# A two-layer diffusion trunk on eight cores: the latents' first forward transforms put among the gate chunks, key and clear work moved, and the prompts' weight fills and late statistics reordered

## The chip, the cores and the metric

The kernel runs on all 8 cores of one Trainium2 chip. Time is the device time of one execution in microseconds (us), set by the slowest core. The even cores (0, 2, 4, 6) have the role "latents", the odd cores (1, 3, 5, 7) the role "prompts"; the cores exchange nothing.

## The reference, cut to what matters

Two layers, for latent tokens (4 sequences of 1024) and context tokens, the prompts (32 sequences of 256). Layer 0 mixes by a gated long convolution of order 2 and by differential attention, layer 1 by grouped-query attention.

```python
# every layer
x = x + gate * mixer(rms_norm(x) * (1 + scale) + shift)     # shift, scale, gate = silu(cond) @ w_mod + b_mod
# layer 0
hy_u, hy_g, q, k, v, df_g = split(h @ w_in)
z, g1, g2 = split(short_conv(hy_u), 3)
for o, g in enumerate((g1, g2)):                            # order 0, then order 1
    z = g * bidir_long_conv(z, filt[:, o, 0], filt[:, o, 1], skip[o])   # product of spectra
y_a = z * silu(hy_g)
o = diff_attention(rope(q), concat(ctx_k, rope(k)), concat(ctx_v, v), lam)
out = concat([y_a, rms_norm(o) * (1 - lam_init) * silu(df_g)]) @ w_out
# layer 1
out = (gqa_attention(rope(norm(q)), concat(ctx_k, rope(norm(k))), concat(ctx_v, v)) * silu(g)) @ w_out
```

Prompts have no rope and no cached context keys. d_model is 1024. The outputs are both y, and the new keys and values of the prompts.

## The kernel before

Each latents core computes one sequence, group `S`. Each prompts core computes two groups of four sequences, `P` and then `Q`. The program of each engine is written out by hand (functions `tensor_program`, `scalar_program`, `vector_program`, `gpsimd_program`, `sync_program`), and the engines wait for each other by named counts (`wait_ge`, `done`). An engine works strictly in the order in which its program was written. There are eight accumulator banks, `pb[0]` to `pb[7]`; `claim(b)` makes TensorE wait until the last reader of a bank is done, `bank_free` names that reader.

**Conv.** `conv(g)` goes over 16 chunks `cc` of 128 columns. A chunk is 16 matmuls of 128x512 (8 for each half `tb` of the tokens). Chunks 0 to 11 are the convolution's input: ScalarE (ACT) copies them out and scales, VectorE (DVE) adds the two other taps (result `u`), TensorE turns eight of them (`turn`) into `zT` and `g1T`. Chunks 12 to 15 are the gate: ACT makes SiLU into `sgt`, DVE multiplies (`gg`).

**Transforms of the latents.** `fft_s` runs `TURNS` for order 0 and order 1. `("F", 0, j)` is a forward block: 16 matmuls of `zT` with a table, ACT copies the odd half (`Ob`), DVE makes sum and difference (`X-`), two products with the filter's spectrum (`prod`) and `Y`. `("I", tb, j)` is an inverse block of 16 matmuls that needs `Y` of `j`; after `I, tb, 3` DVE multiplies by the gate (`z`, or `y` in order 1). Each block reads one table of 512 KB from one of three buffers `ring[n % 3]`. SyncE (SP) loads piece n when piece n - 3 has been used. After each `I, 1, j` TensorE computes one late modulation block (`late_mods`), whose weights GpSimd (POOL) loads.

**Transforms of the prompts.** `fft_p` follows `FFT_P`: inverse blocks `I`, forward blocks `F`, and eight rides `R` for each group, each of one late modulation block and one q chunk. The first forward blocks ride in conv after chunks 12 to 15 (`FIRST_F`).

**Weights.** All blocks of input weights (128 x 8 x 256) are loaded by POOL in order; fill n goes to buffer `W_BUFFER[n]` of four and waits until the block that used the buffer last has been used (`wuse`). Late modulation blocks (`mod_fill(j)`) are in the same queue of POOL, and block j waits for the matmuls of block j - 2 (prompts) or j - 3 (latents). Before the change the prompts' POOL does, for layer 0 of each group: eight conv fills (in P four of them have been made ahead), `mod_fill` 0 and 1, projection fills 0 and 1 (q), `mod_fill` 2 to 7, then projection fills 2 to 7 (k, g, k, g, v, v).

**Projection of the latents, layer 0.** DVE first clears half of each of the two padded q buffers (`qpad`, 64 x 4096 each), sets the ones of `Va`, waits for the rope tables and copies four tiles of turned cached keys; TensorE turns these four tiles (`transposes`, two banks in turn) before its first q chunk. Layer 1 starts in the same way with its own cached keys, without the clears. Its order is q, q, v eight times, then k, then gates; the v block stays in its buffer during all q chunks.

**Statistics.** `next_stats(g, l, t, ...)` on ACT computes the next layer's 1/rms of token tile t (square with sum, Ln, Exp) after the residual sum of t. In `att(P, 0)` the last two, t = 6 and 7, stand at the end of ACT's walk.

## Time and profile before

| | us |
|---|---|
| median of 3 executions | 742.12 (739.77 to 742.61) |
| profiled execution | 742.95 |
| its slowest latents core (core 4), span | 741.8 |
| its slowest prompts core (core 7), span | 741.5 |
| all latents cores (0, 2, 4, 6) | 739.4, 736.9, 741.8, 734.7 |
| all prompts cores (1, 3, 5, 7) | 736.6, 732.0, 738.7, 741.5 |
| TensorE busy, core 4 and core 7 | 629.8 and 665.1 |

A span is the time from a core's first to its last instruction. A row of the time line gives the start, the duration, engine, line and operation, out and in, and how many equal ones were merged; in brackets stands how long the engine was idle before it and what it waited for. TensorE's matmul of 128x512 starts every 0.216 us at the full granted clock and every 0.43 us at half of it.

### The profile page before, as it was taken

To read this page: it belongs to the slowest core of one execution; us is meant where nothing else is said; L and a number is where in the kernel's file an instruction comes from. 1 tells how busy PE (TensorE), PEld (TensorE's weight loads), DVE (VectorE), ACT (ScalarE), POOL (GpSimd) and SP (SyncE) were. 2 spreads that over 40 slices of the span, in tenths; PEclk is the share of its full clock that TensorE was granted. 3 is DMA by queue.
4 is the path that set the end of the run, shared out by engine and by line. 5 is a ranking of instruction groups with operands and counts; after the bars stand their busy time and mean duration, and the time that the engine had idled before them with its cause. 6 is when DMAs were issued, how large, how long until landed. Compare 5 with 4: busy or idle time off the path is not lost.

```text
span 741.5 us, 14281 instructions; the slowest of 8 cores (732.0 to 741.8 us)
## 1 busy us (share of the span) xinstructions
PE 665.1 (90%) x4780; PEld 384.2 (52%) x4780; DVE 469.9 (63%) x851; ACT 442.2 (60%) x913; POOL 112.3 (15%) x107
## 2 busy tenths in 40 slices
PE   2589998889899989999799999898979999898995
PEld 0434544556567635445575676346436544553552
DVE  4938888937278857898543788346516753570586
ACT  3837675653479565655235795796454568844552
POOL 0200100101315301001113153010034400000000
PEclk9989999999999999999999999999999999999999
DMA  7999963757410354707955103395530024383023
GB/s 257 184 169 252 209 130 57 122 108 135 113 68 2 58 86 71 130 5 119 142 115 149 72 3 58 61 175 121 132 57 1 1 36 83 85 209 162 2 100 132
DMA packets 32622, 77.29 MB, mean 104 GB/s; under 512 B 3515, under 2 KB 15676, under 8 KB 32160
## 3 DMA queue, kind: packets, MB, share of 16 engines
q0 software_dynamic: 14512, 44.83, 35.9%
q1 hardware_dynamic: 17424, 30.94, 11.7%
q8 instruction: 42, 0.69, 0.4%
q10 hardware_dynamic: 608, 0.53, 0.3%
q14 instruction: 36, 0.29, 0.1%
HBM read 100.15 MB, written 20.97 MB: 163 GB/s over the span
## 4 chain that ended last, share of the span: by engine, by line
PE 65%; ACT 12%; DVE 9%; DMA 8%; issue 5%; ACTq 1%; DVEq 0%; POOL 0%; POOLq 0%
PE pball L1120 13%; PE pball L1000 13%; PE pball L1366 12%; PE pball L1211 6%; PE pball L1256 4%; DMA sb_ring<-ev_w_in 3%; PE pball L1322 3%; ACT sb_region L2023 3%; PE pball L1243 2%; DMA sb_wbuf<-ev_w_in 2%; ACT sb_region L2026 2%; PE pball L1103 2%; PE pball L963 2%; ACT sb_region L2060 1%; PE pball L1269 1%
## 5 line engine op out<-in xcount | busy, mean ns | idle before, releaser
L2118 ACT ACTIVATE sb_region<-pball 128x1024 bf16<-128x1024 f32 x64 | 64.2, 1019 | 29.4 <-PE pball L1243 29.1
L1120 PE MATMUL pball<-sb_hT,sb_wbuf 128*128 128x512 bf16 x288 | 66.4, 380 | 1.4 <-DVE sb_gate_bc L2897 1.4
L1120 PE MATMUL pball<-sb_region,sb_wbuf 128*128 128x512 bf16 x288 | 67.1, 383 | 0.0
L1896 ACT ACTIVATE sb_ring<-sb_x 128x1024 bf16<-128x1024 f32 (+1 forms) x32 | 33.3, 1041 | 27.3 <-DVE sb_x L2919 22.1
L1366 PE MATMUL pball<-sb_wide,sb_ybuf 128*128 128x256 bf16 (+1 forms) x256 | 47.2, 327 | 1.1 <-DVE sb_ybuf L2875 0.9
L1953 ACT COPY sb_region<-pball 128x512 f32<-128x512 f32 x48 | 27.5, 583 | 31.0 <-PE pball L1000 28.2
L2045 ACT ACTIVATE sb_region<-pball 128x512 bf16<-128x512 f32 x40 | 23.4, 599 | 37.0 <-PE pball L1120 36.8
L1120 PEld LDWEIGHTS pball<-sb_hT,sb_wbuf 128*128 128x128 bf16 x288 | 27.6, 98 | 33.3 <-issue 2.7
L1120 PEld LDWEIGHTS pball<-sb_region,sb_wbuf 128*128 128x128 bf16 x288 | 27.7, 98 | 32.0 <-issue 3.6
L2435 DVE TENSOR_TENSOR sb_region<-sb_region,sb_spec 128x2048 bf16<-128x2048 bf16 x32 | 37.7, 1221 | 7.6 <-ACT sb_region L1936 6.6
L2454 DVE SCALAR_TENSOR_TENSOR sb_region<-sb_region,sb_vA 128x1024 f32<-128x1024 f32 x24 | 30.8, 1282 | 15.2 <-ACT sb_region L1959 15.2
L1322 PE MATMUL pball<-sb_region 128*128 128x130 bf16 x512 | 35.0, 220 | 1.8 <-ACT sb_region L2118 1.1
L2919 DVE TENSOR_TENSOR sb_x<-pball,sb_x 128x512 f32<-128x512 f32 x52 | 35.5, 682 | 0.6 <-PE pball L1366 0.6
L1936 ACT CAST sb_region<-pball 128x1024 bf16<-128x1024 f32 x32 | 30.7, 1026 | 4.4 <-DVE sb_region L2435 2.9
L2826 DVE RECIPROCAL sb_small<-pball 128x6 f32<-128x6 f32 x32 | 6.1, 192 | 42.4 <-PE pball L1322 42.4
L1322 PEld LDWEIGHTS pball<-sb_region 128*128 128x128 bf16 x512 | 30.7, 97 | 3.3 <-issue 2.6
L1366 PEld LDWEIGHTS pball<-sb_wide,sb_ybuf 128*128 128x128 bf16 x256 | 23.9, 98 | 15.4 <-issue 3.3
L1959 ACT ACTIVATE sb_region<-sb_region,sb_vB,sb_vA 128x1024 f32<-128x1024 f32 x24 | 29.9, 1244 | 2.2
L1000 PE MATMUL pball<-sb_region,sb_wbuf 128*128 128x512 bf16 x128 | 30.7, 398 | 0.0
L1366 PE MATMUL pball<-sb_third,sb_ybuf 128*128 128x512 bf16 x128 | 30.3, 380 | 0.0
L1366 PE MATMUL pball<-sb_spec,sb_ybuf 128*128 128x512 bf16 x128 | 30.3, 379 | 0.0
L1000 PE MATMUL pball<-sb_hT,sb_ring 128*128 128x512 bf16 x128 | 29.6, 386 | 0.0
(244 smaller groups left out, 1445.1 us busy)
## 6 DMA issues: line engine op xcount, KB each, us to landing
sb_wbuf<-ev_w_in POOLq DMA_DIRECT2D x20, 512.0 KB, 9.8
y_p<-sb_x SPq DMA_DIRECT2D x16, 512.0 KB, 3.3
sb_wbuf<-od_w_in POOLq DMA_DIRECT2D x14, 512.0 KB, 5.6
sb_ring<-ev_w_in POOLq DMA_DIRECT2D x12, 512.0 KB, 7.3
sb_x<-x_first SPq DMA_DIRECT2D x8, 512.0 KB, 11.7
sb_x<-w_mod_first POOLq DMA_DIRECT2D x4, 1024.0 KB, 20.3
sb_x<-x_second SPq DMA_DIRECT2D x8, 512.0 KB, 9.0
sb_modw<-w_mod_late POOLq DMA_DIRECT2D x8, 512.0 KB, 6.7
```

The costliest lines, as they stand in the source:

```text
L1000: mm = te.matmul(pb[b], wb[:, kc, c2 * 128:(c2 + 1) * 128], xT[:, kc, tb * 512:(tb + 1) * 512], start=(kc == 0), stop=(kc == 7))
L1120: mm = te.matmul(pb[b], wb[:, kc, c2 * 128:(c2 + 1) * 128], HT(*a.tag)[:, kc, tb * 512:(tb + 1) * 512], start=(kc == 0), stop=(kc == 7))
L1211: mm = te.matmul(pb[b][:, 0:256], HT(g, l)[:, kc, n * 128:(n + 1) * 128], wb[:, kc, :], start=(kc == 0), stop=(kc == 7))
L1322: mm = te.matmul(pb[b][:, c:c + 130], E[e % 8][:, col:col + 128], a.Va[:, kt, kv, :], start=(u, b) not in opened, stop=last, skip_group_ch ...
L1366: mm = te.matmul(pb[b][:, c0 % 512:c0 % 512 + n], ybuf[:, kc, t * 128:(t + 1) * 128], w[:, kc, :], start=(kc == 0), stop=(kc == 7))
L1896: ac.activation(junk[:, c0:1024], x_of[g][:, t, c0:1024], AF.Square, accum_out=ss[:, t:t + 1]).then_inc(*done("ada_act", (g, l + 1, "sq", t)))
L1936: ac.copy(Xp[j][:, c], pball[:, b * 512:(b + 2) * 512].rearrange("p (s c) -> p s c", s=2)).then_inc(*done("fft_act", (g, "x", o, sp, j, c)))
L1959: ac.activation(hy.U[cc % 2], rw[:, :, 1:1 + hy.seglen], AF.Identity, bias=vB[:, cc:cc + 1], scale=vA[:, 100 + cc:101 + cc]).then_inc(*don ...
L2118: ac.activation(E[i % 8], pball[:, b * 512:(b + 2) * 512], AF.Exp, scale=a.scale).then_inc(*done("att_act", (a.tag, "E", i)))
L2435: ve.tensor_tensor(prod[:, q], Xp[j], by, ALU.mult).then_inc(*done("fft_dve", (g, "prod", o, sp, j)))
L2454: ve.scalar_tensor_tensor(U, rw[:, :, 0:hy.seglen], vA[:, 88 + cc:89 + cc], U, ALU.mult, ALU.add).then_inc(*done("conv_dve", (g, "U1", cc)))
L2919: ve.tensor_tensor(x_of[g][:, t, c], pb[b], x_of[g][:, t, c], ALU.add).then_inc(*done("wout_dve", (g, l, "x", t, i)))
```

## The change

For the latents:

- `forward_s` replaces the body of the forward block on TensorE, ACT and DVE, and the four forward blocks of order 0 run inside `conv("S")`, one after each of the chunks 12 to 15. `fft_s` then starts with the eight inverse blocks (`FIRST_TURNS`); order 1 keeps `TURNS`. SP loads the tables in the new order. `sgt` gets another place, and the banks of the sums change.
- The two clears of `qpad` move from the start of `proj(S, 0)` to behind the last forward block of order 1 on DVE.
- `turn_cached` and `cached_turned` take over the cached keys: in layer 0 with four banks instead of two and ahead of the wait for rope; in layer 1 at the end of `wout(S, 0)`.
- In layer 1 the last six weight blocks get other buffers, so that k goes where the second q block was and not where v is.

For the prompts:

- Order 1's forward blocks are cut in two in `FFT_P` and set between the rides.
- POOL issues projection fill 2 (the first k block) ahead of `mod_fill` 2 to 7, and fill 3 (gate) after `mod_fill(5)`.
- The statistics of tiles 6 and 7 of P move from the end of `att(P, 0)` to behind chunks 2 and 3 of `conv(Q)` on ACT.

```diff
             if role == "latents":
-                W_BUFFER = [n % 4 for n in range(26)]
+                W_BUFFER = [n % 4 for n in range(20)] + [0, 2, 3, 0, 1, 2]
...
+                FIRST_TURNS = [("I", tb, j) for tb in range(2) for j in range(4)]
...
-            FFT_P = [("I", 0, 0), ("R", 0, 0), ("I", 0, 1), ("R", 1, 0), ("F", 1, 0), ("R", 2, 0), ("F", 1, 1), ("R", 3, 0),
-                     ("R", 4, 0), ("I", 1, 0), ("R", 5, 0), ("I", 1, 1), ("R", 6, 0), ("R", 7, 0)]
+            FFT_P = [("I", 0, 0), ("R", 0, 0), ("I", 0, 1), ("R", 1, 0), ("F", 0, 0), ("R", 2, 0), ("F", 0, 1), ("F", 1, 0),
+                     ("R", 3, 0), ("F", 1, 1), ("R", 4, 0), ("I", 1, 0), ("R", 5, 0), ("I", 1, 1), ("R", 6, 0), ("R", 7, 0)]
...
# TensorE, conv; the same call stands in conv on ACT and DVE
                             if g == "S" and cc % 4 == 3:
-                                late_mods(cc // 4, transposes.next())
+                                late_mods(cc // 4, transposes.next() if cc < 15 else 4)
+                            if g == "S" and cc >= 12:
+                                forward_s(0, cc - 12, first_pairs)
...
# fft_s, all engines
-                        for what, tb, j in TURNS:
+                        for what, tb, j in TURNS if o else FIRST_TURNS:
...
# fft_p, all engines
                         if what == "F":
-                            for j in range(2):
-                                forward(g, o, sp, j, pairs)
+                            forward(g, 1, o, sp, pairs)
...
+                def turn_cached(g, l, banks):
+                    pe.wait_ge("ld_kc", l)
+                    stg = staged[l].rearrange("p (t c) -> p t c", t=4)
+                    for ct, b in enumerate(banks):
+                        claim(b)
+                        for h in range(ATT[g, l].nkv):
+                            mm = te.transpose(pbh[b][:, h * 128:(h + 1) * 128], stg[:, ct, h * 128:(h + 1) * 128], ident_b[:])
...
                 def proj(g, l):
-                    if g == "S":
-                        pe.wait_ge("ld_kc", l)
-                        for ct in range(4):
-                            b = transposes.next()
...
+                    if g == "S" and l == 0:
+                        turn_cached(g, l, (2, 3, 4, 5))
...
# TensorE, wout
                     if l == 0:
+                        turn_cached(g, 1, (1, 4, 5, 6))
                         for t in (6, 7):
                             turn_x(g, 1, t, transposes.next())
...
# POOL
-                            if l == 0 and blk == 2 and g != "S":
-                                for j in range(2, 8):
+                            if l == 0 and blk in (3, 4) and g != "S":
+                                for j in range(2, 6) if blk == 3 else (6, 7):
                                     mod_fill(8 * groups.index(g) + j)
...
# SP
                 def fft(g):
+                    for j in range(4):
+                        piece(d_FfS[j], 8)
...
# ACT, conv and att
+                        if g == "Q" and cc in (2, 3):
+                            next_stats("P", 0, cc + 4, ybuf[:, 2, :], cc + 3)
...
-                        elif what == "N":
+                        elif what == "N" and ((g, l) != ("P", 0) or i < 6):
...
# DVE, fft_s
+                                forward_s(o, j)
+                                if j == 3:
+                                    dve.wait_ge("fft_dve", (g, "Y", 1, 3))
+                                    ve.memset(a.qpad[0][64:128, :, :], 0.0).then_inc(*done("proj_dve"))
+                                    ve.memset(a.qpad[1][0:64, :, :], 0.0).then_inc(*done("proj_dve"))
...
# DVE, proj and wout
-                    if l == 0 and s:
-                        ve.memset(a.qpad[0][64:128, :, :], 0.0).then_inc(*done("proj_dve"))
-                        ve.memset(a.qpad[1][0:64, :, :], 0.0).then_inc(*done("proj_dve"))
                     ve.memset(a.Va[:, :, :, 128:130], 1.0).then_inc(*done("proj_dve", (g, l, "ones")))
                     if s:
+                        if l == 0:
+                            cached_turned(g, l)
                         dve.wait_ge("ld_rope", l)
-                        for ct in range(4):
-                            dve.wait_ge("proj_pe", (g, l, "kc", ct))
...
+                        if l == 0 and t == 7:
+                            cached_turned(g, 1)
                         late.step()
```

## Rows read from the trace of the kernel before

**Rows 1.** Spans and granted clock, cores 4, 5 and 7.

```profile
core 4: 741.8 us, clock 0.950
core 5: 738.7 us, clock 0.983
...
core 7: 741.5 us, clock 0.978
```

**Rows 2.** Chain that ended last, core 7, by engine.

```profile
PE 65%; ACT 12%; DVE 9%; DMA 8%; issue 5%; ACTq 1%; DVEq 0%; POOL 0%; POOLq 0%
```

**Rows 3.** Time line, TensorE, core 7.

```profile
154.33 3.28 PE L1211 MATMUL pball<-sb_ring,sb_hT 128*128 128x256 bf16 x16 [2.19 <-DMA sb_ring<-ev_w_in]
...
269.51 0.61 PE L985 MATMUL pball<-sb_ident_b,sb_region 128*128 128x128 bf16 x8 [2.38 <-DVE sb_region L2467]
269.95 5.30 PE L1000 MATMUL pball<-sb_region,sb_wbuf 128*128 128x512 bf16 x16
...
353.96 0.54 PE L758 MATMUL pball<-sb_sc,sb_ring 128*128 128x2 bf16 x16 [1.65 <-DMA sb_ring<-w_mod_late]
...
366.36 1.91 PE L1211 MATMUL pball<-sb_ring,sb_region 128*128 128x256 bf16 x16 [2.07 <-DMA sb_ring<-ev_w_in]
```

**Rows 4.** Time line, DVE, core 7.

```profile
139.87 2.36 DVE L2435 TENSOR_TENSOR sb_region<-sb_region,sb_spec 128x2048 bf16<-128x2048 bf16 x2 [0.17 <-DVE sb_region L2437]
...
263.75 0.15 DVE L2448 MEMSET sb_region<- 128x4 f32 x4 [2.73 <-ACT sb_rs_P L1902]
```

**Rows 5.** DMA issues at 141.7, 142.3 and 142.8 us, core 7: KB, us to landing.

```profile
sb_ring<-w_mod_late POOLq DMA_DIRECT2D x1, 512.0 KB, 6.5
sb_ring<-ev_w_in POOLq DMA_DIRECT2D x1, 512.0 KB, 11.8
...
sb_wbuf<-ev_w_in POOLq DMA_DIRECT2D x1, 512.0 KB, 13.8
```

**Rows 6.** Time line, TensorE, core 4, order 0.

```profile
175.90 3.61 PE L1052 MATMUL pball<-sb_region,sb_ring 128*128 128x512 bf16 x16 [2.09 <-DVE sb_region L2520]
...
184.56 3.61 PE L1052 MATMUL pball<-sb_region,sb_ring 128*128 128x512 bf16 x16 [1.47 <-DVE sb_region L2508]
191.66 5.12 PE L1036 MATMUL pball<-sb_region,sb_ring 128*128 128x512 bf16 x16 [3.49 <-DMA sb_ring<-FfS]
```

**Rows 7.** Time line, DVE, core 4, gate product and two forward blocks.

```profile
158.89 0.75 DVE L2488 TENSOR_TENSOR sb_region<-sb_region 128x512 bf16<-128x512 bf16 x2
...
176.00 2.48 DVE L2508 TENSOR_TENSOR sb_region<-pball,sb_region 128x512 bf16<-128x512 f32 x4 [0.24 <-DVE sb_region L2520]
...
182.66 2.49 DVE L2508 TENSOR_TENSOR sb_region<-pball,sb_region 128x512 bf16<-128x512 f32 x4 [0.24 <-DVE sb_region L2520]
```

**Rows 8.** DMA issues, core 4: at 179.6 us and at 258.1 us.

```profile
sb_ring<-FfS SPq DMA_DIRECT2D x1, 512.0 KB, 11.8
...
sb_ring<-FinvS SPq DMA_DIRECT2D x1, 512.0 KB, 3.6
```

**Rows 9.** Time line, DVE, core 4, end of order 1 and the first clear.

```profile
256.44 1.30 DVE L2536 TENSOR_TENSOR sb_ybuf<-pball,sb_region 128x1024 bf16<-128x1024 f32 x1 [3.80 <-PE pball L1052]
...
276.14 3.47 DVE L2578 MEMSET sb_region<- 64x4096 bf16 x1 [0.91 <-PE pball L1134]
```

**Rows 10.** Time line, TensorE, core 4, late modulation block and start of layer 0's projection.

```profile
261.35 0.54 PE L758 MATMUL pball<-sb_sc,sb_spec 128*128 128x2 bf16 x16
...
284.52 1.01 PE L1134 MATMUL pball<-sb_ident_b,sb_gate_bc 128*128 128x128 bf16 x8 [8.54 <-DVE sb_region L2585]
285.33 6.08 PE L1120 MATMUL pball<-sb_hT,sb_wbuf 128*128 128x512 bf16 x16
```

**Rows 11.** Time line, TensorE, core 4, layer 1.

```profile
506.82 0.59 PE L1134 MATMUL pball<-sb_ident_b,sb_ring 128*128 128x128 bf16 x4 [4.38 <-DVE sb_region L2585]
507.36 5.98 PE L1120 MATMUL pball<-sb_region,sb_wbuf 128*128 128x512 bf16 x16
...
561.71 3.57 PE L1120 MATMUL pball<-sb_region,sb_wbuf 128*128 128x512 bf16 x8 [5.80 <-DMA sb_wbuf<-od_w_in]
```

More of the change, by code:

```diff
@@ L352, in write_role @@
             ubfs = [RV(OFF_T + 4096, [1024], BF16), RV(OFF_T + 8192, [1024], BF16)]
-            sgt = [RV((OFF_T + 6144 if role == "latents" else 57344) + i * 1024, [512], BF16) for i in range(2)]
+            sgt = [RV(57344 + i * 1024, [512], BF16) for i in range(2)]
             class Hy:
@@ L948, in late_mods, with forward_s @@
                     mod_block(*LATE_MOD[j], modw[j % nmw], b)
+                pieces = [4]
+                def forward_s(o, j, pairs):
+                    n = pieces[0]
+                    pieces[0] += 1
+                    pe.wait_ge(f"ring{n % 3}", n)
+                    table = ring[n % 3][:, 0:2048].rearrange("p (kk c) -> p kk c", kk=8)
+                    for c in range(2):
+                        b = pairs.next()
+                        bank_of["x", "S", o, j, c] = b
+                        for odd in (1, 0):
+                            if o == 0:
+                                pe.wait_ge("conv_dve", ("S", "turned", 3))
+                            else:
+                                pe.wait_ge("fft_dve", ("S", "z", odd, 1))
+                            claim(b + odd)
+                            for kk in range(4):
+                                mm = te.matmul(pb[b + odd], table[:, 4 * odd + kk, 128 * c:128 * c + 128],
+                                               HY["S"].zT[:, 4 * odd + kk, 0, :], start=(kk == 0), stop=(kk == 3))
+                            mm.then_inc(*done("fft_pe", ("S", "x", o, j, c, odd)))
+                        bank_free[b] = [("fft_dve", ("S", "X-", o, j, c))]
+                        bank_free[b + 1] = [("fft_act", ("S", "Ob", o, j, c))]
+                    marks.note(("piece", n), "fft_pe")
                 def forward(g, o, sp, j, pairs):
@@ L1925, in sine, with forward_s @@
                         *done("filt_act", (g, lay, tb)))
+                def forward_s(o, j):
+                    act.wait_ge("filt_dve", ("K-", 1, 3))
+                    n = 4 * o + j
+                    if n >= 2:
+                        act.wait_ge("fft_dve", ("S", "X-", (n - 2) // 4, (n - 2) % 4, 1))
+                    for c in range(2):
+                        act.wait_ge("fft_pe", ("S", "x", o, j, c, 1))
+                        ac.copy(Ob[n % 2][:, c * 512:c * 512 + 512], pb[bank_of["x", "S", o, j, c] + 1]).then_inc(
+                            *done("fft_act", ("S", "Ob", o, j, c)))
                 def forward(g, o, sp, j):
@@ L2004, in fft_p @@
                         if what == "F":
-                            for j in range(2):
-                                forward(g, o, sp, j)
+                            forward(g, 1, o, sp)
                     if g == "P":
@@ L2494, in fft_s @@
                     dve.wait_noted(((g, 0, "conv"), "dve"))
[L2495 to L2498 removed]
+                    a = ATT[g, 0]
                     for o in range(2):
[L2500 removed]
+                        for what, tb, j in TURNS if o else FIRST_TURNS:
@@ L2546, in fft_p @@
                         if what == "F":
-                            for j in range(2):
-                                forward(g, o, sp, j)
+                            forward(g, 1, o, sp)
                             continue
```

124 lines of the change are left out of this document (52 added, 72 removed).

## The prediction, made before the changed kernel was run

> **What bounds the kernel now.** I read the spans of all cores first: the time is the slowest core's, and there are two programs. The slowest latents core takes 741.8 us, the slowest prompts core 741.5 us [rows 1]. So a gain counts only as far as both roles have it, and I make two sums and take the larger. Then I read the chain that ended last: TensorE is 65% of it on core 7 [rows 2]. TensorE is the bound in both roles, and what an edit is worth is the idle time of TensorE that it removes, and the time that the next matmuls lose at half clock. So I went through TensorE's time line of cores 7 and 4 for waits above half a microsecond, and then through DVE, ACT and the DMA landings around each wait that the change touches.
>
> **Prompts, three edits.**
>
> *Late statistics.* At the start of conv(Q) DVE stands still for 2.73 us until ACT is through with the statistics of tile 7 of P [rows 4]; for TensorE this becomes 2.38 us of waiting ahead of the first turn, and the 16 matmuls behind take 5.30 us [rows 3] where 16 such take 3.61 us at full clock [rows 6], 1.69 us lost. With the statistics behind chunks 2 and 3, ACT copies chunk 0 as soon as DVE's last residual sum is done, some 2.7 us sooner, and u of chunk 0 is there 0.6 us before TensorE asks. What hides the moved work (two times square, Ln and Exp) is ACT's own slack in conv: each chunk leaves it over a microsecond idle. If that cover were gone, chunk 4's copies would come late, but TensorE is three chunks ahead in its six banks. Gain 4.07 us at most, 2.4 us if the clock loss stays; I take 4.0.
>
> *Fills.* In P TensorE waits 2.19 us for the first k block and then runs 16 half-width matmuls in 3.28 us where 1.91 us is the full-clock value [rows 3]: 3.56 us. This block is issued behind the last modulation block and lands after 11.8 us, the block ahead of it after 6.5 us and the gate block behind it after 13.8 us [rows 5]. After the change it is issued when conv ends, into an idle queue, and lands before the first ride. But the gate block now enters ahead of mod_fill(6) and (7). The transfers are one stream: three blocks issued from 141.74 to 142.78 us land by 156.6 us [rows 5], 4.9 us each. After the change five of them follow each other from ride 2 on, at about 126 us: mod 4, mod 5, gate, mod 6, mod 7. They end 24.5 us later, at 150.5 us, and ride 7 wants the last at 149.3 us (it begins 2.6 us ahead of the k block, which is asked for at 154.33 - 2.19, and 0.2 us less for the small waits that go). So of the 3.56 us about 1.2 us comes back as a wait in ride 7. ACT also has the roots of Q to finish before it can copy the first k tile. I take 2.0 us, between 0 (other prompts cores show less of this wait) and 3.6. In Q the wait is 2.07 us and the clock stays full [rows 3]; there a modulation block was late already, by 1.65 us [rows 3], the same count of transfers ends 2.4 us after ride 7 wants it, and I take 0.5 us, between -2.4 and +2.1.
>
> *The cut forward blocks.* DVE does the four half blocks of order 1 back to back; the last one starts after 0.17 us of idle [rows 4]. The last inverse block needs the last of them, so another order on TensorE moves small waits about and does not bring the end of the chain forward. I take 0, between -0.5 and +1.
>
> Sum for the prompts: 4.0 + 2.0 + 0.5 = 6.5 us; with all bounds 0 to 10.
>
> **Latents.**
>
> *Forward blocks in the gate chunks.* Order 0 has TensorE idle for 2.09, 1.47 and 3.49 us, and a second time 2.09 us, and 16 matmuls in 5.12 instead of 3.61 us [rows 6]: 10.65 us. Now four chunks and four forward blocks alternate, 6.9 us of TensorE each pair. DVE needs 6.66 us for a forward block, from one start to the next [rows 7], and 0.75 us for the two gate products, 7.4 us: it falls behind by half a microsecond a pair, but the first three inverse blocks (10.4 us) stand between the last forward block and the need of its Y, so no wait. The new danger is the tables: the inverse blocks use one every 3.5 us and piece n can be asked for only when n - 3 is used, so a piece has 6.9 us to land. Alone it takes 3.6 us, in the burst of four weight blocks that POOL issues at the end of conv 11.8 us [rows 8], and this burst now falls on the inverse blocks. 11.8 - 6.9 = 4.9 us, once, as the burst lasts for some 24 us. I take a gain of 5.5 us, between 4.2 and 10.7.
>
> *Clears.* Two times 3.47 us, each with 0.91 us of idle ahead (the first is shown) [rows 9]. Behind the last forward block DVE has 3.80 us of idle before the first y product [rows 9]. So y is late by 3 to 5 us, and behind it waits the modulation block at 261.35 us [rows 10], whose bank y must free. With 3.47 us each, y ends 0.2 us before; with the idle counted as part of the clear, 1.4 us after. I take a loss of 1.4 us, between 0 and 1.4. The Trainium skill (VectorE: DVE Perf Modes, Zero memsets can be issued as uint32) says that a memset takes one cycle per element whatever the type; at its 0.96 GHz 4096 elements would be 4.27 us by estimate, which the row's 3.47 us alone does not bear out and 3.47 + 0.91 us does; by the one the sum has a loss of 1.2 us, by the other none.
>
> *Start of the projection.* TensorE waits 8.54 us there, and its first 16 matmuls take 6.08 us instead of 3.61 [rows 10]: 11.0 us. What is left is four turns and two DVE copies. I take 9.9, between 8.5 and 11.
>
> *Layer 1.* Before its first q chunk TensorE waits 4.38 us for the copies of cached keys, then runs 5.98 instead of 3.61 us [rows 11]. The turned tokens come late too, so I take 4.4, between 2 and 6.7. The first k chunk waits 5.80 us for weights and takes 3.57 us for 8 matmuls [rows 11] instead of 1.8: 7.6 us. In the new buffers the block is asked for some 30 us sooner. DVE's rope chain is the next limit behind it; I take 6.9, between 5.8 and 7.6.
>
> Sum for the latents: 5.5 - 1.4 + 9.9 + 4.4 + 6.9 = 25.3 us; core 4 would end at 716.5 us and no longer set the time.
>
> **The sum.** The profiled execution took 742.95 us, 1.15 us more than its longest span, 741.8 us. Core 7: 741.5 - 6.5 + 1.15 = 736.15 us. The profiled execution is 0.83 us above the median of the three shown, so 735.3 us; core 5, at 738.7 us and with smaller waits of its own, ends near the same time, and one of four slow cores is a little above. I say 735.7 us. Most of what the change does would be unseen in the time, since the latents then have 19 us to spare.
>
> **Rivals.** (1) As forecast, the prompts set the end and gain 4 to 10 us: 732 to 738.4 us, chance 0.68. (2) The fills gain nothing, because the gate block only trades places with the modulation blocks, and only the 2.4 us of conv(Q) or little more is left: 739.7 us. For it: the stream of transfers is full through the rides [rows 5], and a modulation block was late even before [rows 3]. Against it: the k block leaves the crowded part. Chance 0.20. The Trainium skill (DMA: Bandwidth & Descriptors, Issuing engines are not separate DMA queues) says that transfers of any issuing engine run on the same 16 DMA engines and interleave. By that rule no bandwidth is won by an earlier place in a queue, only order, and the time would be that of this rival; the trace agrees so far as a table of SP's queue took 11.8 us amid POOL's burst. (3) Slower: modulation blocks 5, 6 and 7 share the stream with the gate block and each lands after 11.8 us, as the row shows for a block with others around it, against about 9 us between issue and use. Three waits of 3 us in each group are 18 us, less 6.5: 754 us. It decides from a landing of some 9.5 us on. Against it: the block ahead landed in 6.5 us. Chance 0.05. (4) More than forecast: the later waits of the prompts for value weights go as well, or the latents' lighter traffic speeds up the prompts: 730 us, chance 0.07.
>
> **Range and chances.** 0.5%, 3.7 us, is about what a measurement of this kernel can tell from no change: faster is below 738.4 us. Case 1 lies almost wholly below, case 4 too; case 2 lies within; case 3 is slower. The range reaches from 731.5 (bounds of the prompts' sum, part of case 4) to 740 us (case 2). Faster 0.73, same 0.22, slower 0.05.
>
> **What would show it.** In the new profile: latents cores at 710 to 722 us and prompts cores at 726 to 736 us; conv(Q) without a wait for its first turn; in P the first k matmul at once behind ride 7, and a wait for a modulation block in ride 6 or 7 instead; on core 4 one wait for FinvS early in order 0, none for Y; the projection's first matmul within 2 us of the last turn; no wait at the first k chunk of layer 1. The prediction is wrong if a prompts core does not get 4 us shorter, or if a latents core still is the slowest.

## The result, and the profile after

The changed kernel takes 734.2 us (median of five runs, 729.44 to 735.62), the kernel before 742.12 us beside it. The ratio is 0.9895, 95% interval [0.9855, 0.9934]: about 1% faster, and 1.5 us below the 735.7 us forecast. On another chip, where most of the experiments ran, the two are 731.77 and 741.59 us, 0.9867 [0.9833, 0.9901]. `order_back`, `clears_homes_back` and `ride_ahead` ran on a third chip and `ride_mod_ahead` on a fourth, each beside the kernel before, so that across chips the ratios are to be compared and not the microseconds. Some executions of every kernel run at a lower granted clock on four cores or more and take up to 14% longer; all medians, means and ratios leave them out.

The spans of the profiled execution, against [rows 1]:

```profile
core 1: 727.5 us, clock 0.990
...
core 3: 728.6 us, clock 0.986
core 4: 714.4 us, clock 0.972
core 5: 732.7 us, clock 0.975
...
core 7: 728.2 us, clock 0.984
```

The latents cores have gone from the end of the list to its start: 712.9 to 714.4 us, forecast 710 to 722. The prompts cores are at 727.5 to 732.7 us, forecast 726 to 736, and one of them ends last. The chain that ended last, now on core 5, is again made of TensorE:

```profile
PE 62%; DVE 12%; ACT 11%; DMA 8%; issue 5%; SPq 1%; POOL 0%; DVEq 0%; ACTq 0%; POOLq 0%
```

**Prompts.** TensorE's time line of core 7 (start, duration, engine, line, operation, count, and in brackets the idle time ahead with what ended it), against [rows 3]. Lines have moved: L985 is now L1011, L1000 is L1026, L1211 is L1224, L758 is L759.

```profile
150.14 1.89 PE L1131 MATMUL pball<-sb_hT,sb_wbuf 128*128 128x512 bf16 x8
...
152.27 1.92 PE L1224 MATMUL pball<-sb_ring,sb_hT 128*128 128x256 bf16 x16
...
188.46 1.91 PE L1269 MATMUL pball<-sb_wbuf,sb_hT 128*128 128x256 bf16 x16 [1.46 <-DMA sb_wbuf<-ev_w_in]
...
261.89 0.61 PE L1011 MATMUL pball<-sb_ident_b,sb_region 128*128 128x128 bf16 x8
262.33 3.62 PE L1026 MATMUL pball<-sb_region,sb_wbuf 128*128 128x512 bf16 x16
...
346.87 3.65 PE L1119 MATMUL pball<-sb_wide,sb_region 128*128 128x256 bf16 x32 [1.94 <-DVE sb_region L2488]
...
352.49 0.54 PE L759 MATMUL pball<-sb_sc,sb_ring 128*128 128x2 bf16 x16
...
354.61 1.91 PE L1224 MATMUL pball<-sb_ring,sb_region 128*128 128x256 bf16 x16
```

The four waits of [rows 3] are gone: the first k block of P runs at once behind ride 7 and in 1.92 us instead of 3.28, the first turn of conv(Q) has nothing ahead of it and the 16 matmuls behind it take 3.62 us instead of 5.30, and in Q neither a modulation block nor the first k block is waited for. The 1.2 us wait in ride 6 or 7 of P that the prediction added does not come. Left are DVE's lateness at the last inverse block (1.94 us in Q on all four cores and in P on three; on core 7 the 8 matmuls of an earlier ride ran at half clock, 3.28 us, and took most of that wait's place) and a wait for value weights.

How much each stretch gave is read best between two matmuls of the same number (a core's matmuls counted in order of their start), as the order of the stages is the same in both kernels. Worked out from the traces of the four prompts cores (1, 3, 5, 7):

```
matmuls                         before, us                 changed, us
637 to 955  rides, first k, P   43.1 43.9 43.0 45.8        43.0 on all four
955 to 1114 value weights, P    26.7 22.5 25.8 25.4        24.3 24.0 23.1 23.5
1591 to 1750 start of conv(Q)   25.8 25.9 25.8 25.8        23.3 on all four
1750 to 2068 rest of conv(Q)    59.9 59.8 58.8 60.7        58.2 on all four
2068 to 2386 rides, first k, Q  40.8 39.5 40.6 41.0        39.3 on all four
```

The means fall by 1.0, 1.4, 2.5, 1.6 and 1.2 us, together 7.6 of the 8.0 us by which the mean span of these cores falls (737.2 to 729.25 us). Not all of that is the change's. In the execution before, cores 7 and 5 ran 25.5 and 23.0 us at a granted clock of 0.81 (below, under the hardware), which by estimate cost them 4.8 and 4.3 us, 2.3 us on the mean of the four. Of this 0.4 us lies in the rest of conv(Q): the 0.6 us that core 5 shows there is nothing else. The remaining 1.9 us lie outside the five stretches, where the changed kernel lost some 1.5 us again in other places, much of it at half clock. The four cores fell by 9.1, 3.4, 6.0 and 13.3 us; the 3.4 us of core 3, whose waits were the smallest, are under the 4 us that the prediction had set as a sign of being wrong.

**Latents.** TensorE on core 4, against [rows 6, 10, 11]:

```profile
161.41 3.62 PE L969 MATMUL pball<-sb_region,sb_ring 128*128 128x512 bf16 x16
164.87 3.62 PE L1026 MATMUL pball<-sb_hT,sb_wide 128*128 128x512 bf16 x16
168.32 3.62 PE L969 MATMUL pball<-sb_region,sb_ring 128*128 128x512 bf16 x16
...
190.64 13.22 PE L1065 MATMUL pball<-sb_region,sb_ring 128*128 128x512 bf16 x48 [4.49 <-DMA sb_ring<-FinvS]
...
257.34 0.54 PE L759 MATMUL pball<-sb_sc,sb_spec 128*128 128x2 bf16 x16 [1.26 <-DVE sb_ybuf L2570]
...
272.76 3.61 PE L1131 MATMUL pball<-sb_hT,sb_wbuf 128*128 128x512 bf16 x16 [0.56 <-DVE sb_region L2607]
...
487.10 6.59 PE L1131 MATMUL pball<-sb_region,sb_wbuf 128*128 128x512 bf16 x16 [1.60 <-DVE sb_region L2343]
```

Chunks and forward blocks alternate, with no gap but 0.49 us ahead of the first forward block. Order 0 has one wait, for an inverse table, of 4.49 us where 4.9 was summed. The table was asked for at 179.3 us, right behind the burst's five issues (176.3 to 179 us), and landed about as late as the one of [rows 8]; the issue, with KB and us to landing:

```profile
sb_ring<-FinvS SPq DMA_DIRECT2D x1, 512.0 KB, 11.1
```

The clears, in DVE's time line of core 4, against [rows 9]:

```profile
248.20 3.47 DVE L2555 MEMSET sb_region<- 64x4096 bf16 x1 [0.98 <-DVE sb_region L2475]
252.58 3.47 DVE L2556 MEMSET sb_x<- 64x4096 bf16 x1 [0.91 <-PE pball L1065]
255.98 2.40 DVE L2570 TENSOR_TENSOR sb_ybuf<-pball,sb_region 128x1024 bf16<-128x1024 f32 x2
```

From one clear's start to the next it is 4.38 us, so the idle time shown ahead of a clear belongs to its price, and y is late by the 1.26 us that TensorE waits at 257.34 us; the larger of the two prices in the prediction, 1.4 us, was right. The Trainium skill (VectorE: DVE Perf Modes, Zero memsets can be issued as uint32) gives one cycle per element, 4.27 us by estimate, and the trace agrees with 4.38.

### The profile page after: what moved, and what is told of

Its sections match the earlier page's. It is cut to its first block, busy times and chain, and to the rows that moved or that the text cites. A ratio compares the mean times of both kernels' runs of the same rounds, so it can differ in the third digit from the quotient of the medians.

```text
span 732.7 us, 14283 instructions; the slowest of 8 cores (712.9 to 732.7 us)
## 1 busy us (share of the span) xinstructions
PE 663.7 (91%) x4780; PEld 385.4 (53%) x4780; DVE 470.5 (64%) x851; ACT 441.1 (60%) x913; POOL 112.3 (15%) x107
## 3 DMA queue, kind: packets, MB, share of 16 engines
q1 hardware_dynamic: 17424, 30.94, 11.8%
## 4 chain that ended last, share of the span: by engine, by line
PE 62%; DVE 12%; ACT 11%; DMA 8%; issue 5%; SPq 1%; POOL 0%; DVEq 0%; ACTq 0%; POOLq 0%
PE pball L1379 13%; PE pball L1131 12%; PE pball L1026 12%; PE pball L1224 6%; DVE sb_region L2486 4%; DMA sb_x<-w_mod_first 4%; PE pball L1269 4%; PE pball L1335 3%; ACT sb_region L2047 3%; PE pball L1256 3%; ACT sb_region L2050 3%; DMA sb_wbuf<-ev_w_in 2%; ACT sb_region L2084 2%; DMA sb_x<-x_first 2%; PE pball L1282 1%
## 5 line engine op out<-in xcount | busy, mean ns | idle before, releaser
L1131 PE MATMUL pball<-sb_region,sb_wbuf 128*128 128x512 bf16 x288 | 66.1, 379 | 0.0
L1912 ACT ACTIVATE sb_ring<-sb_x 128x1024 bf16<-128x1024 f32 (+1 forms) x30 | 31.2, 1039 | 25.3 <-DVE sb_x L2955 21.8
L1980 ACT COPY sb_region<-pball 128x512 f32<-128x512 f32 x48 | 27.6, 582 | 29.1 <-PE pball L1026 24.5
L2069 ACT ACTIVATE sb_region<-pball 128x512 bf16<-128x512 f32 x40 | 23.3, 598 | 35.8 <-PE pball L1131 35.7
L1131 PEld LDWEIGHTS pball<-sb_hT,sb_wbuf 128*128 128x128 bf16 x288 | 27.4, 97 | 32.9 <-issue 2.2
L1026 PE MATMUL pball<-sb_region,sb_ring 128*128 128x512 bf16 x128 | 29.1, 379 | 0.0
L1026 PE MATMUL pball<-sb_hT,sb_ring 128*128 128x512 bf16 x128 | 28.9, 379 | 0.0
## 6 DMA issues: line engine op xcount, KB each, us to landing
sb_x<-w_mod_first POOLq DMA_DIRECT2D x4, 1024.0 KB, 20.4
```

The source lines that it names most:

```text
L1026: mm = te.matmul(pb[b], wb[:, kc, c2 * 128:(c2 + 1) * 128], xT[:, kc, tb * 512:(tb + 1) * 512], start=(kc == 0), stop=(kc == 7))
L1131: mm = te.matmul(pb[b], wb[:, kc, c2 * 128:(c2 + 1) * 128], HT(*a.tag)[:, kc, tb * 512:(tb + 1) * 512], start=(kc == 0), stop=(kc == 7))
L1912: ac.activation(junk[:, c0:1024], x_of[g][:, t, c0:1024], AF.Square, accum_out=ss[:, t:t + 1]).then_inc(*done("ada_act", (g, l + 1, "sq", t)))
```

## The experiments

### Each role's edits alone

`latents_only` is the changed kernel with the prompts' three edits taken out:

```diff
-FFT_P: ... ("F", 0, 0), ("R", 2, 0), ("F", 0, 1), ("F", 1, 0), ("R", 3, 0), ("F", 1, 1), ("R", 4, 0) ...
+FFT_P: ... ("F", 0, 0), ("F", 0, 1), ("R", 2, 0), ("F", 1, 0), ("F", 1, 1), ("R", 3, 0), ("R", 4, 0) ...
...
-if l == 0 and blk in (3, 4) and g != "S":
-    for j in range(2, 6) if blk == 3 else (6, 7):
+if l == 0 and blk == 2 and g != "S":
+    for j in range(2, 8):
...
-if g == "Q" and cc in (2, 3):
-    next_stats("P", 0, cc + 4, ybuf[:, 2, :], cc + 3)
...
-elif what == "N" and ((g, l) != ("P", 0) or i < 6):
+elif what == "N":
```

> Only the four latents edits; the prompts' order, fills and statistics are those of the kernel before. Theory A (the prompts set the time, and gain by their own edits alone): latents cores 711 to 718 us as in the changed kernel, prompts cores 731 to 742 us as before, time 739 to 743 us, no change against before. Rival B (the prompts' cores gained more than their own edits are worth because the latents' transfers are spread otherwise): the slowest prompts core is at 736 us or less and the time 1% below before with no prompts edit at all.

Measured: 737.92 us, ratio to before 0.9977 [0.9958, 0.9996]; latents cores 713.4 to 717.0 us, prompts cores 731.2 to 736.4 us. Some 21 us of the latents' time (736.6 to 715.5 us on the mean of all executions) buy 0.2% of the kernel's. That bears out A for most of it, and leaves B a part, which is a real one: the stretch of the value weights in P, 22.8, 22.7, 24.2 and 22.7 us here, is shorter than before on three cores of four although no prompts edit is in.

`prompts_only` is the kernel before with those three edits put in.

> Only the three prompts edits; the latents' program is that of before. Theory A: prompts cores 726 to 733 us as in the changed kernel, latents cores 738 to 742 us, and these now set the time: 739 to 743 us, no change. Rival B: the prompts cores gain only the 6.5 us that was summed for them, the slowest at 734 to 736 us, because the rest came from the latents' traffic.

Measured: 738.68 us, 0.9969 [0.9946, 0.9991]; prompts cores 730.0 to 731.0 us, latents cores 733.3 to 738.0 us, and these end last. Neither role's edits alone reach half of the 1%: each is capped by the other role. But now the value-weight stretch is 26.0, 26.6, 25.5 and 25.4 us, longer than in the changed kernel, with the same prompts program.

The spans of all executions on this chip say how large that part is. The prompts cores take, on the mean, 735.8 us in the kernel before, 734.7 with the latents' edits alone, 731.0 with their own alone and 728.5 (`again`, below) with both. Their own edits give 4.8 us, the latents' edits 1.1 us more alone and 2.5 us more on top of them. (The kernel before beside `again` took 736.7 us, so the two parts are good to about a microsecond.)

### Who delays the prompts' value weights

POOL's issues on prompts core 1 of `prompts_only`, at 169.7, 170.4 and 171.3 us, and TensorE's wait for the block behind them, issued at 179.59 us (it lands after 10.6 us):

```profile
sb_ring<-ev_w_in POOLq DMA_DIRECT2D x1, 512.0 KB, 7.2
sb_region<-ev_w_out POOLq DMA_DIRECT2D x1, 512.0 KB, 13.7
sb_wbuf<-ev_w_in POOLq DMA_DIRECT2D x1, 512.0 KB, 16.0
```
```profile
190.32 3.32 PE L1255 MATMUL pball<-sb_wbuf,sb_hT 128*128 128x256 bf16 x16 [2.91 <-DMA sb_wbuf<-ev_w_in]
```

With the latents' program of before, POOL of core 4 asks for a modulation block and the projection's four weight blocks in one burst, from 167.4 to 170 us, when conv's last modulation block is used. In the changed kernel the forward blocks stand between the chunks, and the same burst goes out from 176.3 to 179 us. `prompts_held` is `prompts_only` with one wait on the latents' POOL:

```diff
 for blk in range(8 if l == 0 else 10):
+    if (g, l, blk) == ("S", 0, 0):
+        pool.wait_noted(("piece", 10))
```

> The prompts edits alone, as in prompts_only, and on the latents cores one wait more: POOL asks for the projection's four weight blocks only once TensorE has used three inverse blocks of order 0, about 20 us later. Theory B (the prompts' wait for P's second value block in prompts_only is made by the latents' burst on the shared memory): the wait of 1.9 to 3.2 us falls to 1 us or less, the value block behind the out weights lands after 9 to 12 us instead of 15 to 16, and that segment takes 22.8 to 24 us instead of 25.4 to 26.6. Theory A (the wait comes from the cores' own queue: out weights and two value blocks one behind the other): the segment stays at 25.4 us or more. The latents' program still sets the time: 735 to 740 us.

The same three issues on the same core, with the same distances between them, and TensorE where the wait was:

```profile
sb_ring<-ev_w_in POOLq DMA_DIRECT2D x1, 512.0 KB, 5.5
sb_region<-ev_w_out POOLq DMA_DIRECT2D x1, 512.0 KB, 9.6
sb_wbuf<-ev_w_in POOLq DMA_DIRECT2D x1, 512.0 KB, 11.9
```
```profile
186.65 0.40 PE L1242 MATMUL pball<-sb_ybuf,sb_region 64*128 64x256 bf16 x4 [0.84 <-ACT sb_region L2047]
187.19 1.91 PE L1255 MATMUL pball<-sb_wbuf,sb_hT 128*128 128x256 bf16 x16
```

The wait is gone on all four prompts cores and the stretch is 22.2, 22.0, 22.0 and 22.0 us. Nothing on the prompts cores was changed, so theory B is shown: a wait on one core made by other cores' transfers. All four latents cores were held back together, so whether one of them or all make the wait is not shown. The other traces agree: on the mean of the four cores the stretch takes 25.1 and 25.9 us with the latents' program of before (`before`, `prompts_only`), 22.9 to 23.7 in the seven traces with the new one, and 22.1 to 22.3 with the burst held. The prompts cores are 4.0 us shorter than in `prompts_only`, 727.0 us on the mean of all executions. The kernel takes 735.4 us, 0.9919 [0.9895, 0.9943], less than `prompts_only`, as the latents cores end sooner too (732.2 against 735.6 us on the mean): core 4 waited 1.66 and 1.48 us for its own tables of order 0 in `prompts_only` and only once, 0.99 us, here.

### The prompts' edits one by one

`stats_back` puts the statistics of P's tiles 6 and 7 back into the second stage of attention.

```diff
-if g == "Q" and cc in (2, 3):
-    next_stats("P", 0, cc + 4, ybuf[:, 2, :], cc + 3)
...
-elif what == "N" and ((g, l) != ("P", 0) or i < 6):
+elif what == "N":
```

> The changed kernel with the statistics of P's tiles 6 and 7 back in the second stage of attention. Theory A: the 2.4 us wait ahead of the first turn of conv(Q) and the 1.7 us that its first 16 matmuls lost are back, prompts cores 3 to 4 us longer than in the changed kernel, time 737 to 739 us. Rival C (the wait was covered by a later one, so removing it only moved it): prompts cores within 1 us of the changed kernel's, time 734 us.

Core 7 and core 1, TensorE at the start of conv(Q):

```profile
263.98 0.61 PE L1011 MATMUL pball<-sb_ident_b,sb_region 128*128 128x128 bf16 x8 [2.38 <-DVE sb_region L2516]
264.42 5.30 PE L1026 MATMUL pball<-sb_region,sb_wbuf 128*128 128x512 bf16 x16
```
```profile
263.36 0.61 PE L1011 MATMUL pball<-sb_ident_b,sb_region 128*128 128x128 bf16 x8 [2.36 <-DVE sb_region L2516]
263.80 3.62 PE L1026 MATMUL pball<-sb_region,sb_wbuf 128*128 128x512 bf16 x16
```

The wait is back on all four cores (the stretch is 25.8 us against 23.3), so 2.5 us are the edit's in every run. The half clock behind it came on core 7 alone here, on three of the four cores before and on none in `latents_only`, where the wait is the same: its 1.7 us are paid or not for the same wait. The time, 733.91 us, 0.9930 [0.9903, 0.9957], overlaps the changed kernel's interval and lies only just outside that of `again`, so it cannot give the size. The prompts cores' spans can: 731.1 us on the mean of all executions against 728.5 in `again`, 2.6 us. C is out.

`fills_back` puts the six modulation blocks ahead of the first k block again and leaves the order of the blocks as changed.

> The changed kernel with the six late modulation blocks of each prompts group asked for together ahead of the first k block, as before. Theory A (the prediction's sum): prompts cores 2.5 us longer, time 736 to 737 us, with the wait of 2 us for the first k block back in P and in Q and of 1.7 us for a modulation block in Q. Rival D (the fills are worth twice what was summed, since no new wait came in ride 7 and the Q side gained too): prompts cores 5 to 7 us longer, time 739 to 741 us. Rival C: nothing, 734 us.

Measured: 734.54 us, 0.9920 [0.9888, 0.9952]. In P the first k block is waited for on core 3 (shown) and for 0.31 us on core 7, whose stretch gets no longer by it; in Q it is the weight block asked for behind it, and on all four (1.0 to 2.0 us), core 1 here:

```profile
153.73 1.91 PE L1224 MATMUL pball<-sb_ring,sb_hT 128*128 128x256 bf16 x16 [1.04 <-DMA sb_ring<-ev_w_in]
```
```profile
357.19 1.89 PE L1131 MATMUL pball<-sb_region,sb_wbuf 128*128 128x512 bf16 x8 [1.91 <-DMA sb_wbuf<-ev_w_in]
```

By the stretches the fills are worth 0.3 us in P on the mean (0 to 1.2) and 1.7 us in Q (1.2 to 2.2), and by the spans of all executions 1.8 us together (730.3 against 728.5 us). That is nearest A's 2.5 us in size, with the two groups the other way round, and D's 5 to 7 us are out. There is no wait for a modulation block in Q, though the kernel before had one of 1.65 us on core 7 [rows 3]. That one may hang on the order of the blocks, which the next run puts back.

`order_back` has the half blocks in pairs again, with the fills as changed.

> The changed kernel with the four half blocks of order 1 in pairs between the rides, as before. Theory A (DVE's chain of four half blocks sets when the last inverse block can start, whatever TensorE does between): the last inverse block of the mixer starts at the same time within 0.3 us in P and in Q, the segment from the 637th to the 796th matmul stays within 0.3 us, and the time does not change. Rival E: the cut gave the prompts a microsecond a group, and that is missing here.

In P the last inverse block moves by 0.2 us at most, as A said. In Q of core 5, though:

```profile
341.50 0.54 PE L759 MATMUL pball<-sb_sc,sb_ring 128*128 128x2 bf16 x16 [1.11 <-DMA sb_ring<-w_mod_late]
...
351.59 0.54 PE L759 MATMUL pball<-sb_sc,sb_ring 128*128 128x2 bf16 x16 [1.02 <-DMA sb_ring<-w_mod_late]
```

Modulation blocks are late in rides 5 and 7, and the stretch of Q from the 2227th to the 2386th matmul takes 18.6, 20.1, 20.1 and 20.4 us against 18.6: 1.2 us on the mean. A holds for DVE's chain and misses what the order does to the transfers: with the half blocks cut apart three of the rides come sooner, each frees its place sooner, and the next block is asked for sooner. On core 5 in Q, counted from the 2227th matmul, three modulation blocks are asked for 1.0, 1.5 and 0.8 us sooner in the changed kernel than here and land after 5.2, 5.3 and 9.5 us instead of 4.8, 7.6 and 11.9. This gain and that of the fills cannot be added: undone one at a time they cost 1.2 and 1.7 us in Q, and both together gave 1.2 us against the kernel before and 2.0 us against `latents_only`, which has the latents' new program. The ratio, 0.9879 [0.9828, 0.9931], rests on two executions and cannot tell.

### Two latents edits

`clears_homes_back` undoes the clears' place and the weight homes in the changed kernel.

```diff
-W_BUFFER = [n % 4 for n in range(20)] + [0, 2, 3, 0, 1, 2]
+W_BUFFER = [n % 4 for n in range(26)]
 ...
-if j == 3:
-    dve.wait_ge("fft_dve", (g, "Y", 1, 3))
-    ve.memset(a.qpad[0][64:128, :, :], 0.0)...
-    ve.memset(a.qpad[1][0:64, :, :], 0.0)...
 ...
+if l == 0 and s:
+    ve.memset(a.qpad[0][64:128, :, :], 0.0)...
+    ve.memset(a.qpad[1][0:64, :, :], 0.0)...
```

> The changed kernel with two of the latents edits undone, which act in stages far apart: the two clears stand again at the start of layer 0's projection, and the weight blocks of layer 1 are again in buffers n modulo 4. Expected by the sums of the prediction: at the projection's start a wait of 7 to 8.5 us for DVE comes back and the wait of 1.3 us for y goes, so that the projection of layer 0 starts 7 to 10 us later; at the first k chunk of layer 1 a wait of 5.8 us for a weight block and 1.8 us of half clock come back, 6 to 7.6 us. Latents cores 727 to 732 us against 713 to 718, and the time of the kernel still that of the changed kernel, 731 to 735 us, since the prompts end at 726 to 731 us. Rival: the start of the projection was repaired by the cached keys' banks and by the forward blocks alone, and the clears cost nothing there.

TensorE of core 4, at the start of the projection and at the first k chunk of layer 1:

```profile
278.46 5.82 PE L1131 MATMUL pball<-sb_hT,sb_wbuf 128*128 128x512 bf16 x15 [9.35 <-DVE sb_region L2603]
...
548.59 3.57 PE L1131 MATMUL pball<-sb_region,sb_wbuf 128*128 128x512 bf16 x8 [5.63 <-DMA sb_wbuf<-od_w_in]
```

Both waits are back, and the wait for y is gone. Latents cores take 727.4 to 731.6 us, 13 to 18 more than in the changed kernel; they end level with the prompts cores (726.3 to 729.5 us), and core 0 ends last. The time is 731.32 us, 0.9854 [0.9806, 0.9902] from two executions, no more than the changed kernel's. The rival is out, and 15 us of one role are worth nothing that can be measured as long as it does not end later than the other.

### Towards a faster kernel

`burst_held` is the changed kernel with the wait of `prompts_held`. `out_early` adds one thing on the prompts: the last out-weight block is asked for one place sooner (`if blk == 5` in place of `blk == (6 if l == 0 else 5)`), in an empty queue. `again` is the changed kernel on the same chip.

> The changed kernel itself, on the same chip as the runs beside it, for comparison. Expected: 733 to 735 us, prompts cores 727 to 732 us, latents cores 713 to 719 us; the segment of P in which the value weights are waited for (from the 955th to the 1114th matmul of a prompts core) 23 to 24 us.

> The changed kernel with the same wait for the latents' burst. The latents have some 14 us to spare. Theory B: the prompts' wait for P's second value block (1.0 to 1.5 us, and 1.6 us of half clock behind it on some cores) shrinks by 0.5 to 1.5 us, time 0 to 1.5 us below the changed kernel; on the latents the wait of 4.5 us for an inverse table in order 0 goes, and returns at least in part in order 1. Theory A: nothing changes on the prompts.

> As burst_held, and the prompts ask for their last block of layer 0's out weights one place earlier in POOL's queue, some 15 us sooner, where the queue is empty, so that the value blocks no longer share the bandwidth with it. Expected if the cores' own queue is what is left of the wait: no wait for value weights in P and none in Q (0.9 us before), prompts cores 1 to 3 us shorter than in the changed kernel, time 731 to 733 us. Rival: what was waited for is the block issued at 180 us, which has only 7.5 us to land whatever is ahead of it, and nothing is gained.

```
                    us      ratio to before          value weights of P, us
again             731.77   0.9867 [0.9833, 0.9901]   22.9 23.5 23.3 24.9
burst_held        729.96   0.9855 [0.9815, 0.9894]   22.2 22.2 22.2 22.4
out_early         729.83   0.9837 [0.9804, 0.9870]   22.0 22.0 22.2 22.0
```

`again` came out below the 733 to 735 us expected of it. `burst_held` takes 1.4 us out of the stretch, as B says. What `out_early` adds in P is 0.2 us, so there its rival is nearer the truth; in Q it took the wait for value weights, up to 0.6 us in `burst_held` and 0.9 in the changed kernel. By the times the three cannot be told apart; the prompts cores' spans are 728.5, 727.0 and 726.7 us on the mean of all executions. On the latents core 4 the table wait went from 4.11 us to 2.97 us, later in the same order, and a late modulation block is waited for behind it, 1.21 us.

The largest wait then left is DVE's 1.94 us ahead of the last inverse block. `ride_ahead` is `out_early` with ride 6 ahead of that block:

```diff
-("R", 5, 0), ("I", 1, 1), ("R", 6, 0), ("R", 7, 0)
+("R", 5, 0), ("R", 6, 0), ("I", 1, 1), ("R", 7, 0)
```

> As out_early, and in the mixer of both prompts groups ride 6 goes ahead of the last inverse block instead of behind it. In the changed kernel TensorE waits 1.94 us there for DVE, in P and in Q, and a ride takes 2.3 us. Theory A (the wait is only DVE's lateness and any TensorE work can fill it): both waits go, each group 1.5 to 2 us shorter, prompts cores 723 to 727 us, time 726 to 729 us. Rival F: the modulation block of ride 6 is asked for only 7 us ahead then and is waited for in its turn, or the first k block's rope chain behind it is what ends last, and nothing is gained.

Theory A failed. On core 5, in P and in Q:

```profile
144.28 0.54 PE L759 MATMUL pball<-sb_sc,sb_modw 128*128 128x2 bf16 x16 [2.01 <-DMA sb_modw<-w_mod_late]
...
348.09 0.54 PE L759 MATMUL pball<-sb_sc,sb_modw 128*128 128x2 bf16 x16 [4.53 <-DMA sb_modw<-w_mod_late]
```

The wait for DVE is gone and one for the ride's own weights stands in its place, 0.5 to 3.1 us on the four cores in P and 2.5 to 4.5 us in Q. The stretches from the 637th to the 1114th matmul and from the 2227th to the 2386th are 1.3 and 3.9 us longer than in `out_early` on the mean: 734.54 us, 0.9885 [0.9846, 0.9923]. In Q the block was issued at 336.36 us, behind a weight block issued at 334.83, and was used 11.7 us later. `ride_mod_ahead` lets it pass that weight block:

```diff
-for j in range(2, 6) if blk == 3 else (6, 7):
+for j in range(2, 7) if blk == 3 else (7,):
```

> As ride_ahead, and the modulation block of ride 6 is asked for ahead of the weight block of the gates instead of behind it. In ride_ahead TensorE waited 2.0 to 2.3 us (P) and 4.3 to 4.5 us (Q) for that block. Theory G (it was late because the weight block was ahead of it in the same stream of transfers): the block lands 2 to 5 us sooner, the wait is 0 in P and 0 to 2 us in Q, prompts cores 723 to 728 us, time 726 to 730 us, a microsecond or more below out_early. Rival H (the block can't be asked for before ride 4 has freed its place, and 7 us are too short in Q whatever is ahead; the block behind it then is late for ride 7): the waits for modulation blocks in Q stay at 2 us or more in sum, time as out_early or above, 730 to 733 us.

```profile
340.62 0.54 PE L759 MATMUL pball<-sb_sc,sb_modw 128*128 128x2 bf16 x16
...
343.65 3.65 PE L1119 MATMUL pball<-sb_wide,sb_region 128*128 128x256 bf16 x32 [0.74 <-DVE sb_ybuf L2596]
```

Core 5, Q: issued at 333.29 us, 3.1 us sooner, it lands after 5.0 us instead of 11.5 and is used 7.3 us after its issue without a wait. G holds for the wait: 728.57 us, 0.9845 [0.9816, 0.9874], prompts cores 720.8 to 724.3 us. Against `again` the stretches from the 637th to the 1114th matmul in P fall from 66.6 to 64.0 us on the mean, that of Q from the 2227th to the 2386th from 18.7 to 17.4, together 3.8 us, of which 2.2 us are new against `out_early`. The times do not show it: the ratio is 0.22% below that of `again`, 1.6 us, and not below that of `out_early` (0.9837), and all three intervals overlap.

## Why the prediction came out as it did

The value, the sign and the first rival's place are right: the prompts set the end, the latents have 14 us and more to spare. The size is right partly by luck. The prompts cores gain 8.2 us on the mean of all executions of `again` and of the kernel before beside it; `prompts_only` gives 4.8 us of these to the prompts' own edits, for which 6.5 were summed, and the rest came only with the latents' edits, which the sum had at nothing. Step by step:

- **Late statistics**, 4.0 us: 2.5 us on every core, and 1.2 us more on the mean of the four for the half clock behind the wait (the stretch shows 1.6, of which 0.4 is the clock of 0.81), 3.7 in sum. By `stats_back` and `latents_only` the second part is not certain in a given run; over the 12 core traces with the wait in it came four times.
- **Fills in P**, 2.0 us, and **in Q**, 0.5 us: the stretches gave 1.0 and 1.2 us, `fills_back` 0.3 and 1.7. In P core 7 was the extreme of four (2.8 us; the others 0.9, 0.1 and nothing), and I priced the edit on it. The wait of 1.2 us in ride 7 of P did not come. The failed step is the stream's end, 24.5 us behind ride 2: on core 7 the weight block, asked for at 135.48 us, landed after 5.1 us and the last modulation block, asked for at 142.63 us, after 6.9, at 149.5 us, just ahead of ride 7. The modulation blocks are held back by their places, which the rides free, and not only by one another.
- **The cut forward blocks**, 0: this step failed in Q, where with the new fills they are worth 1.2 us (`order_back`). I followed only DVE's chain, which indeed does not move, and not the transfers that the rides start. It is also what kept the predicted wait away in Q.
- **Value weights in P**, not in the sum: 1.4 us on the mean, a part of rival 4 that came true. Between four traces in which the prompts run the same program up to there its mean moves by 0.8 us, so the figure is rough; by the spans of `prompts_only` and `again` the latents' edits are worth 2.5 us to the prompts. The landing of 11.8 us amid the latents' own burst [rows 8] was in my sum for the latents; that the same burst lies on the prompts' transfers, and that moving it moves their waits, I had named only as a chance of 0.07 with other things.
- **Sum of the prompts**, 6.5 us: 8.0 by the spans of the two profiled executions, which is the 1.5 us by which the time was overrated. In those spans 2.3 us are the clock of 0.81 in the execution before, which no edit took away. The statistics and the fills in P were overpriced; the order of the blocks, the fills in Q and the latents' burst made up for it.
- **Latents**, 25.3 us for core 4: 27.4 in the profiled executions, of which by estimate 4.3 are the 23.0 us at 0.81 before; all latents cores fell by 21.9 us on the mean of all executions on the second chip (736.4 to 714.5). On core 4 the forward blocks gave 4.0 us between the 721st and the 1009th matmul and 4.5 on the mean of four cores (5.5 summed); the clears cost 1.3 (1.4); from the modulation block that waits for y to the end of the first 16 matmuls of the projection it is 30.1 us before and 19.0 after, 11.0 (9.9); from the first output matmul of layer 0 to the first q chunk 50.5 and 45.8, 4.7 (4.4); from there to the first attention matmul of layer 1 96.3 and 90.1, 6.2, of which 1.2 is the clock of 0.81, and 4.9 to 5.0 on cores 2 and 6, which had no such stretch there (6.9): the layer-1 term was too large.
- **Rival 2**, the fills gain nothing and the time is 739.7 us: all five executions of the changed kernel lie below (729.4 to 735.6 us), and by `fills_back` the place in the queue alone is worth about 2 us. **Rival 3**, slower: the modulation blocks landed after 5.2, 7.7 and 6.9 us on core 7 in P, under the 9.5 from which it decides. In Q one of them did land after 9.5 to 11.6 us on the four cores; it was not waited for, as it is used 12.6 us after its issue (core 5) and not about 9. `ride_ahead` shows that its mechanism is real once a ride is asked for 3 us sooner.

## What to carry to other kernels

Where two programs run beside each other on one chip, a wait for a transfer has to be looked for on the other core as well: before the order of a core's own queue is changed, see what the neighbours ask for in the same 15 us, and move a burst that nobody needs yet. Where a matmul group carries a weight load with it, its place in TensorE's order is also the place of the next load in the queue; an edit of the one is to be costed in the other. And price a wait on the mean of the cores that run the same program, not on the one that shows it largest.

## What the runs showed of the hardware

**A burst on the latents cores lengthens the landings on the prompts cores.** The third of three like blocks on a prompts core lands after 16.0 us with the latents' burst and after 11.9 without (`prompts_only`, `prompts_held`). The Trainium skill (DMA: Bandwidth & Descriptors, Measured (HBM→SBUF, 128 partitions, SWDGE, issued from GpSimd)) says that with both cores of a memory domain streaming each gets about half of its bandwidth; the trace agrees in direction.

**A granted clock of 0.81, on cores in pairs.** Busy time per engine, granted clock (PEclk) and traffic from 104 to 108.5 us in the kernel before, on cores 1, 6 and 7:

```profile
104.00:108.50 4.50, 4.50 (x22) 2.02 (x21) 4.40 (x6) 3.20 (x6) 0.00 (x0) 1.00 0.23 46
```
```profile
104.00:108.50 4.50, 4.50 (x18) 1.76 (x17) 2.21 (x6) 1.91 (x3) 1.06 (x2) 0.81 0.46 113
```
```profile
104.00:108.50 4.50, 4.50 (x19) 1.87 (x18) 4.40 (x6) 2.72 (x5) 0.00 (x0) 0.81 0.09 17
```

TensorE was busy throughout on all three. In this execution cores 6 and 7 have five such stretches at the same times, 25.5 us together, cores 4 and 5 four of their own, 23.0 us, and cores 0 to 3 none. 25.5 us at 0.81 are by estimate 4.8 us lost on core 7, a third of the 13.3 us by which its span fell, and 23.0 us are 4.3 us on core 5, most of the 6.0 by which its span fell; no such stretch is in the profile of the changed kernel. What sets them off is open.

**The same wait does not always cost the same.** Behind the 2.4 us wait ahead of conv(Q) the 16 matmuls took 5.30 us on one core and 3.62 us on the other three (`stats_back`); they took 5.30 us or nearly so on three of four cores in the kernel before and 3.62 us on all four in `latents_only`.
